# A feed-forward opening with two products of the second pair moved up, its row tiles turned inside the product ahead, and the first difference made in PSUM

**Profiler page.** One profiled execution on the slowest core, in us unless ns is written; L12 is line 12 of the kernel. 1 busy time (PEld: TensorE's weight loads), 2 busy tenths in 40 slices (PEclk: granted clock), 3 DMA queues, 4 the chain that ended last, 5 costly groups with the idle time before them and its releaser, 6 DMA issues. The chain is left out here.

```text
span 2701.6 us, 39695 instructions
## 1 busy us (share of the span) xinstructions
PE 2652.9 (98%) x14131; PEld 2263.2 (84%) x14131; DVE 2126.0 (79%) x2430; ACT 1434.2 (53%) x1814; POOL 308.2 (11%) x387
## 2 busy tenths in 40 slices
PE   8999999999999999999979999999999999999997
PEld 7888888888888888888868888888888888888886
DVE  7788888888666554433678898898989989898898
ACT  4365555555644332223565656656666665656663
POOL 1000000000011010000000112212121221212110
PEclk9999999999999999999999999999999999999999
DMA  5344444445634334445635679889897988979785
GB/s 183 116 144 128 144 128 139 133 132 160 203 102 131 92 133 140 140 140 178 211 93 165 203 188 206 175 216 204 188 200 192 204 179 214 195 186 210 187 200 190
DMA packets 473020, 450.62 MB, mean 167 GB/s; under 512 B 15314, under 2 KB 359510, under 8 KB 470632
## 3 DMA queue, kind: packets, MB, share of 16 engines
q1 hardware_dynamic: 417240, 329.30, 39.6%
q0 software_dynamic: 45328, 101.38, 20.7%
q10 hardware_dynamic: 10368, 18.88, 1.8%
HBM read 346.73 MB, written 102.76 MB: 166 GB/s over the span
## 5 line engine op out<-in xcount | busy, mean ns | idle before, releaser
L1863 ACT CAST cell_parts<-cells 128x1024 fp32r<-128x1024 f32 x325 | 342.0, 1052 | 316.3 <-PE ps L1390 129.5
L2841 DVE TENSOR_TENSOR cell_parts<-cells,cell_parts 128x1024 fp32r<-128x1024 f32 x314 | 383.4, 1221 | 78.7 <-ACT cell_parts L1863 78.5
L1322 PE MATMUL ps<-hl,cell_parts 128*128 128x512 f32 x1408 | 353.1, 393 | 2.8 <-ACT hl L1847 1.6
L2198 POOL DMA_DIRECT2D down_products<-arena x252 | 216.7, 980 | 838.8 <-ACT arena L1914 815.1
L1322 PEld LDWEIGHTS ps<-hl,cell_parts 128*128 128x128 f32 x1408 | 260.1, 189 | 54.3 <-ACT hl L1847 1.8
L2232 DVE TENSOR_TENSOR w_lo<-raw,w_hi 128x2048 fp32r<-128x2048 f32 x68 | 155.7, 2290 | 149.9 <-ACT w_hi L1494 146.2
L1322 PE MATMUL ps<-h_t,cell_parts 128*128 128x512 f32 x1056 | 265.0, 393 | 3.7 <-issue 2.6
L1322 PEld LDWEIGHTS ps<-h_t,cell_parts 128*128 128x128 f32 x1056 | 194.6, 189 | 42.7 <-issue 3.0
L1390 PE MATMUL ps<-cell_parts,act_rows_parts 128*128 128x512 f32 x560 | 221.1, 395 | 0.0
L1388 PE MATMUL ps<-cell_parts,act_parts 128*128 128x512 f32 x560 | 220.9, 395 | 0.0
L1494 ACT CAST w_hi<-raw 128x2048 fp32r<-128x2048 f32 x69 | 131.7, 1908 | 151.1 <-PE ps L943 107.4
(11 more groups left out here) (373 smaller groups left out, 5513.6 us busy)
## 6 DMA issues: line engine op xcount, KB each, us to landing
down_products<-arena POOLq DMA_DIRECT2D x280, 256.0 KB, 5.5
quads<-in_w_in SPq DMA_DIRECT2D x116, 512.0 KB, 4.1
cells<-in_ffn_w_down SPq DMA_DIRECT2D x80, 512.0 KB, 6.3
cells<-in_ffn_w_gate SPq DMA_DIRECT2D x77, 512.0 KB, 6.2
cells<-in_ffn_w_up SPq DMA_DIRECT2D x66, 512.0 KB, 6.8
arena<-in_ffn_w_down SPq DMA_DIRECT2D x64, 512.0 KB, 5.6
raw<-in_w_in SPq DMA_DIRECT2D x30, 1024.0 KB, 5.6
raw<-in_w_out SPq DMA_DIRECT2D x24, 1024.0 KB, 5.0
```

What stands on the lines that cost most here:

```text
L1322: return pe.matmul(ps[:, bank, :], part_hi[:, j, :], h[:, j, :, :].rearrange("p r t -> p (r t)"), start=opens, stop=(j == HALF - 1), skip_ ...
L1863: act.copy(hi_cells[hi_slot(i, pos)], cell_rows[cell_of(i, source)]).then_inc(op_hi_ready, 1)
L2198: pool.dma_start(dst, src, accum_op=ALU.add).then_inc(acc_added[s], 16)
L2841: dve.tensor_tensor(cell_lo[cell_of(i, source if apart is None else apart)], cell_rows[cell_of(i, source)], f32(hi_cells[hi_slot(i, pos)]) ...
```

**Old kernel.**

| what | value |
|---|---|
| median of 3 runs | 2704.67 us (2704.16 to 2704.77) |
| profiled execution, its own time | 2703.2 us |
| its span in the profile | 2701.6 us |
| TensorE matmul busy (PE) | 2652.9 us (98%) |
| VectorE busy (DVE) | 2126.0 us (79%) |
| ScalarE busy (ACT) | 1434.2 us (53%) |
| mean granted TensorE clock | 0.995 |
| chain that ended last | PE 45%, DVE 2%, issue 1%, ACT 1% |

**Computes.**

```python
mix_out = jnp.einsum("btd,de->bte", merged, w_out[l])
x = x + rms_norm(mix_out, norm_mix_post[l])
h = rms_norm(x, norm_ffn_pre[l])
gate = causal_dwconv(jnp.einsum("btd,df->btf", h, ffn_w_gate[l]), ffn_conv_w[l], ffn_conv_b[l])
up = jnp.einsum("btd,df->btf", h, ffn_w_up[l])
ffn_out = jnp.einsum("btf,fd->btd", jax.nn.gelu(gate, approximate=True) * up, ffn_w_down[l])
x = x + rms_norm(ffn_out, norm_ffn_post[l])
```

**Modification.** The products (1, G1) and (1, G2) of the second pair go from behind the opening to its third and fourth place, and (1, G5) to its ninth; their weight rows are loaded early into free space (`early_rows`), with their low parts beside them (`early_lo`). The order of the turned operands becomes G1, G2, G5, G3, G6, G7, G4 in place of G1, G2, G3, G7, G5, G6, G4. The operand of G5, a difference of two left halves, is no longer made by VectorE: the lower left half is turned, and two matmuls per bank with a negated identity subtract the high and the low part of the already turned G1 operand in PSUM. Turns and their `less_hi` steps are placed in the middle of products or between their high and low half (`middle`, `between`). The remaining sums of products of the first pair go back to the scheme that the later pairs use, and the two taps of the convolution and one gelu move up. The orders of ScalarE's, VectorE's and SP's work in the opening follow. Bank, cell and semaphore bookkeeping is left out here.

```diff
-OPENING = [(0, q) for q in (G1, G2, G3, G7, G5, G6, G4)]
+OPENING = [(0, G1), (0, G2), (1, G1), (1, G2), (0, G5), (0, G3), (0, G6), (0, G7), (1, G5), (0, G4)]
 HALF_TIME = [(2, G1), (2, G5), (2, G6), (2, G2), (2, G7), (2, G3), (0, D7), (2, G4), (1, D7),
              (3, G1), (3, G5), (3, G6), (3, G2), (3, G7), (3, G3), (0, D1), (3, G4), (1, D1)]
-FIRST = OPENING + [(1, q) for q in (G1, G2, G5, G6, G7, G3, G4)] + HALF_TIME
+FIRST = OPENING + [(1, q) for q in (G6, G7, G3, G4)] + HALF_TIME
...
-TURNS = (G1, G1, G2, G2, G3, G3, G7, G7, G5, G5, G6, G6, G4, G4)
+TURNS = (G1, G1, G2, G2, G5, G5, G3, G3, G6, G6, G7, G7, G4, G4)
...
+        early_rows, early_lo = ({q: t[:, 12288 + Q * k:12288 + Q * (k + 1)] for k, q in enumerate((G1, G2))} for t in (h_rows, hl_flat))
...
@@ -740,6 +746,10 @@
             load_quad(0, 0, A21)
             load_quad(0, 0, A22)
             store_x1(2)
+            sp.wait_ge(unit_done, ALL_OUT)
+            for k, q in enumerate((G1, G2)):
+                sp.dma_start(early_rows[q].rearrange("p (j n) -> p j n", j=HALF), w_up_d[:, HALF * k:HALF * (k + 1), 0:P])\
+                    .then_inc(read_back[3], 16)
             store_x1(3)
 
...
@@ -1251,30 +1264,34 @@
                     pe.wait_ge(o_evac, 4 + 14)
                 elif r == 4:
                     pe.wait_ge(o_evac, 4 + 16)
-                elif r == 11:
-                    pe.wait_ge(product_copied, copied(0, 0, G5))
                 if q in (G1, G2):
                     pe.wait_ge(xn_ready, 2 + TT + n + 1)
                     rows = x_rows[:, n, LEFT if q == G1 else RIGHT]
+                elif q == G5:
+                    pe.wait_ge(xn_left, 2 + n + 1)
+                    rows = x_rows[:, 2 + n, LEFT]
                 elif q == G3:
                     pe.wait_ge(xn_ready, 2 + TT + 2 + n + 1)
                     rows = x_rows[:, 2 + n, RIGHT]
+                elif q == G6:
+                    pe.wait_ge(h_summed, T_OPS + 2 + 2 * n)
+                    rows = x_rows[:, n, LEFT]
                 elif q == G7:
-                    pe.wait_ge(h_summed, T_OPS + 1 + n)
+                    pe.wait_ge(h_summed, T_OPS + 1 + 2 * n)
                     rows = rows_t3[:, n, :]
-                elif q == G5:
-                    pe.wait_ge(h_summed, T_OPS + 3 + n)
-                    rows = rows_t1[:, n, :]
-                elif q == G6:
+                else:
                     pe.wait_ge(h_summed, T_OPS + 5 + n)
-                    rows = x_rows[:, n, LEFT]
-                else:
-                    pe.wait_ge(h_summed, T_OPS + 7 + n)
                     rows = x_rows[:, n, RIGHT]
                 for j in range(HALF):
 
                     mm = pe.matmul(ps[:, TURN_BANKS[r] + j // 4, (j % 4) * P:(j % 4 + 1) * P], rows[:, j * P:(j + 1) * P],
                                    ident[:, :], start=(j % 4 == 0), stop=False, is_transpose=True, skip_group_check=True)
+                if q == G5:
+                    for b in range(2):
+                        for part in range(2):
+                            mm = pe.matmul(ps[:, TURN_BANKS[r] + b, :], neg_ident[:, :],
+                                           h_of[G1][:, 4 * b:4 * b + 4, part, n * P:(n + 1) * P], start=False, stop=False,
+                                           skip_group_check=True)
                 mm.then_inc(turned2, 1)
...
@@ -1327,12 +1345,14 @@
                                      skip_group_check=True)
 
                 pe.wait_ge(op_hi_ready, o + 1)
-                opens = q in (G1, G5, G2) or (opening(i, x) and q in (G3, G7))
-                if opening(i, x) or pos % 2 == 0:
+                opens = q in (G1, G5, G2)
+                if opening(i, x) or early(i, x, q) or pos % 2 == 0:
                     for j in range(HALF):
                         by_hi(j, opens and j == 0)
-                    for r in turned_between:
-                        less_hi(r)
+                        if j == HALF // 2 - 1 and middle is not None:
+                            middle()
+                    if between is not None:
+                        between()
                     pe.wait_ge(op_lo_ready, o + 1)
                     for j in range(HALF):
...
@@ -1400,39 +1415,46 @@
             def need(count):
                 pe.wait_ge(h_op_lo, T_OPS + count)
 
-            def first_product(pos, turned_between=()):
-                times_h(0, 0, TURNS[2 * pos], pos, OPENING_BANKS[pos], turned_between)
+            def first_product(pos, between=None, middle=None):
+                x, q = OPENING[pos]
+                times_h(0, x, q, pos, OPENING_BANKS[pos], between, middle)
+
+            def turns(*rows):
+                def turned():
+                    for turn, r in rows:
+                        turn(r)
+                return turned
 
             need(3)
-            first_product(0, (3,))
+            first_product(0, middle=turns((less_hi, 3)))
             need(4)
             first_product(1)
-            for r in range(4, 6):
-                turn_pieces(r)
-                less_hi(r)
+            first_product(2, turns((turn_pieces, 4)))
+            less_hi(4)
+            turn_pieces(5)
             turn_pieces(6)
+            first_product(3, middle=turns((less_hi, 5), (less_hi, 6)))
             turn_pieces(7)
+            turn_pieces(8)
             need(6)
-            first_product(2, (6, 7))
-            turn_pieces(8)
-            turn_pieces(9)
+            product(0, 0, G5, 4, turns((less_hi, 8), (turn_pieces, 9)), turns((less_hi, 7)))
+            turn_pieces(10)
+            less_hi(9)
             need(8)
-            first_product(3, (8, 9))
-            turn_pieces(10)
+            product(0, 0, G3, 5)
+            turn_pieces(11)
+            less_hi(10)
             need(10)
-            first_product(4, (10,))
-            turn_pieces(11)
+            product(0, 0, G6, 6, middle=turns((less_hi, 11)))
             turn_pieces(12)
-            less_hi(11)
+            turn_pieces(13)
+            need(12)
+            product(0, 0, G7, 7)
             less_hi(12)
-            need(12)
-            pe.wait_ge(product_copied, copied(0, 0, G1))
-            first_product(5)
-            turn_pieces(13)
             less_hi(13)
+            product(0, 1, G5, 8)
             need(14)
-            pe.wait_ge(product_copied, copied(0, 0, G6))
-            first_product(6)
+            product(0, 0, G4, 9)
             ff_step(0, len(OPENING))
             with pe.Fori(1, LAST) as i:
...
@@ -1856,30 +1880,31 @@
                 else:
                     act.wait_ge(op_done, ops_before(i) + pos - 2)
                 source = source_of(x, q)
-                if q in (G1, G2, G4, D1, D2, D3):
+                if early(i, x, q):
+                    act.wait_ge(read_back[3], 32)
+                elif q in (G1, G2, G4, D1, D2, D3):
                     act.wait_ge(*landed(i, source))
                 else:
                     act.wait_ge(weights_summed, summed(i, sum_of(x, q)))
-                act.copy(hi_cells[hi_slot(i, pos)], cell_rows[cell_of(i, source)]).then_inc(op_hi_ready, 1)
+                rows = early_rows[q] if early(i, x, q) else cell_rows[cell_of(i, source)]
+                act.copy(hi_cells[hi_slot(i, pos)], rows).then_inc(op_hi_ready, 1)
 
             def keep_product(i, p, q, bank):
...
@@ -1974,44 +1999,51 @@
                 pieces_rest(r)
             out_half_squares(3, 0)
             hi(0, 0)
+            hi(0, 1)
             out_half_squares(3, 1)
             pieces_hi(3)
-            hi(0, 1)
+            pieces_rest(3)
             x1_square(2)
-            pieces_rest(3)
+            hi(0, 2)
             x1_square(3)
             keep_product(0, 0, G1, 4)
-            for r in range(4, 6):
-                pieces_hi(r)
-                if r == 5:
-                    hi(0, 2)
-                pieces_rest(r)
+            hi(0, 3)
+            pieces_hi(4)
+            hi(0, 4)
+            pieces_rest(4)
+            pieces_hi(5)
             pieces_hi(6)
+            pieces_rest(5)
+            hi(0, 5)
+            pieces_rest(6)
             pieces_hi(7)
-            hi(0, 3)
-            pieces_rest(6)
+            pieces_hi(8)
             pieces_rest(7)
-            pieces_hi(8)
+            pieces_rest(8)
             pieces_hi(9)
-            hi(0, 4)
-            pieces_rest(8)
+            keep_product(0, 0, G5, 6)
+            hi(0, 6)
+            hi(0, 7)
             pieces_rest(9)
             pieces_hi(10)
-            hi(0, 5)
-            keep_product(0, 0, G5, 3)
+            pieces_hi(11)
             pieces_rest(10)
-            pieces_hi(11)
+            pieces_rest(11)
+            keep_product(0, 0, G6, 4)
+            hi(0, 8)
             pieces_hi(12)
-            pieces_rest(11)
+            first_tap(0, 0, 0)
+            pieces_hi(13)
+            hi(0, 9)
             pieces_rest(12)
-            hi(0, 6)
-            pieces_hi(13)
             pieces_rest(13)
```

(181 more changed lines are left out.)

14 lines of the change are left out of this document (6 added, 8 removed).

**Outcome.** Faster: a run takes 0.71% less time than it did.

The kernel took 2685.34 us (median, 2682.72 to 2687.70) against 2704.41 us before: ratio 0.9929, 95% interval 0.9916 to 0.9941, or 19.1 us less. The span of the profiled execution fell from 2701.6 to 2682.1 us.

What follows compares the result with a forecast made beforehand. The prediction took the stretch as bound by a ping-pong between TensorE, VectorE and ScalarE, not one engine alone. Idle -14.5, clock -3 and added matmuls +2.1 gave about -15.4 us: 2689 us, range 2681 to 2700.

Steps and rivals of the forecast that it cites:

- about 20 us idle: TensorE between 1350 and 1437 us: 19.9 of 87 us stand idle, of which about 14.5 us were expected to go.
- The eight added matmuls: TensorE gains eight 512-column matmuls; four took 1.07 us, so 2.1 us are added.
- A steadier clock: Gives back some 3 us more: 16 transposes took 3.65 us after the long stop and 1.91 us later.
- The 5.41 us stop: TensorE's stop ahead of the third operand's transposes, waiting for a VectorE difference; filled with two second-pair products, gone nearly whole.
- The 4.50 us stop: TensorE's stop ahead of a second-pair product, expected to go nearly whole.
- the other waits: The rest of TensorE's 19.9 us idle beside the 5.41 and 4.50 us stops; half of it was to go.
- turns the left and right rows without a VectorE difference: Named as part of what the change does between 1350 and 1437 us; given no size of its own.
- The way to a slower kernel: Two extra weight loads, 6.8 us or more each, hold ScalarE's casts; old stops return, some 2713 us; slower: 0.04.
- The bound from VectorE's work: VectorE was busy 60.8 of the 87 us, so the stretch cannot shrink by much more than 25 us.

**Why the prediction was right, and where it was wrong.**

The forecast was 2689 us, 15.4 us faster, in a range of 2681 to 2700; the kernel took 2685.3 us, 19.1 us faster. TensorE's idle time in the feed-forward opening fell from 21.2 to 6.1 us, in a stretch (from the fourth turn to the product (2,G2)) that shrank from 92.5 to 72.0 us, and with it went the slow clock behind the stops. The main cause is not the one that the forecast put first: with the moved products, the turns inside products and the difference in PSUM all undone, 12.5 of these 20.5 us were still gained, by what was left of the change: the new order of the work on TensorE, VectorE and ScalarE, with the earlier taps and gelu and the first pair's sums.

**The sum, term by term.** Of about 20 us idle (19.9 in the forecast's window, 21.2 in the stretch), 14.5 were forecast to go; 15.1 went. The eight added matmuls were put at 2.1 us; in the trace each group of four takes 1.01 us from its start to the next instruction's, 2.0 us in all. A steadier clock was put at 3 us, and this is the mis-sized term: TensorE's busy time fell by 5.4 us with 2.0 us of work added, so its other rows became 7.4 us shorter. The sum is -15.1 - 7.4 + 2.0 = -20.5 us in the stretch; 1.1 us came back as waits later on.

When the three longest stops of the kernel before were filled with useless matmuls, every wait staying, the clock stayed at 1.00, that is at 2.4 GHz, and the kernel was some 3.8 us faster, its stretch 3.4 us shorter. The page "TensorE: Matmul & The Clock Gate" of the Trainium skill, section "What's actually happening", says that "the default state is throttled, and activity releases the throttle"; the filled stops agree with it, with a granted clock of 1.00 in place of 0.93. In that run TensorE's own rows became five to six us shorter (an estimate: 79.1 us busy, some 13 of them fillers, against 71.3 before), so the clock makes up most of the 7.4 us. Only 3.4 us of it shortened the stretch while the waits stood. That the rest counted in the changed kernel because those waits are gone there is an inference; no run shows it by itself.

**Which stops would go.** The 5.41 us stop ahead of the turns of G7 (the fourth turned operand, where the forecast named the third) went whole, as forecast. The 4.50 us stop ahead of (1,G7) did not go "nearly whole": 2.76 us are left, waiting for the copy of (1,G6). The total came right partly by luck, because the other waits fell from 11.3 us (21.2 - 5.41 - 4.50) to 3.3 us (6.1 - 2.76), where half was forecast to go.

**The reason given for it was only partly right.** The forecast credited the moved products with filling the first stop. Put back behind the first pair, they cost 5.0 us of the stretch, and no 5.41 us stop came back but one of 2.31 us. With the turns put outside the products the stretch grew by 7.2 us; with both undone by 6.8 us, no more than with the turns alone, since some turns and corrections hide inside the moved products. Making the first difference in PSUM, which the forecast named beside them, is worth 1.6 us of the stretch. With all three undone, the stretch was still 80.6 us, and with the third moved product, (1,G5), back as well, 80.1 us. That kernel took 2691.6 us, 0.47% less than the kernel before. So 12.5 of the 20.5 us came with what was left: the order of the turned operands, of the turns against the products, and of ScalarE's and VectorE's lists, with their banks, the earlier taps and gelu, and the first pair's sums in the later pairs' scheme. The forecast gave none of these a term; it came nearest with "turns the left and right rows without a VectorE difference".

**What the order does.** The trace of the kernel before shows what held its first stop. The VectorE rows just ahead of it:

```profile
1357.68 1.28 DVE L2808 SCALAR_TENSOR_TENSOR arena<-arena,small 128x1024 f32<-128x1024 f32 x1
1358.87 2.54 DVE L2831 TENSOR_TENSOR cells<-cells 128x1024 f32<-128x1024 f32 x2
1362.57 1.22 DVE L2841 TENSOR_TENSOR cell_parts<-cells,cell_parts 128x1024 fp32r<-128x1024 f32 x1 [1.17 <-ACT cell_parts L1863]
1363.72 2.35 DVE L2985 TENSOR_TENSOR arena<-arena 128x1024 f32<-128x1024 f32 x2
```

The first row makes the last half of h that the difference (the last row) needs. Behind it in the list stand two weight sums, a wait of 1.17 us for a cast and a low part, so that the difference begins 4.8 us later, and TensorE's turns of it at 1365.08. In the new order the turns there use halves of h as they are, or a difference made right behind its half, so no turn waits at that point for this difference. The stop ahead of (1,G7) is of another kind, as ScalarE's rows in the kernel before show:

```profile
1414.50 0.63 ACT L1892 ACTIVATE arena<-arena 128x512 f32<-128x512 f32 x1 [1.59 <-DVE arena L2883]
1415.04 1.03 ACT L1863 CAST cell_parts<-cells 128x1024 fp32r<-128x1024 f32 x1
1415.97 0.58 ACT L1878 COPY arena<-ps 128x512 f32<-128x512 f32 x1
```

(1,G6) ended at 1412.1 us, but its copy stood behind half of the gelu, which waited 1.59 us for VectorE's taps, and behind a weight cast. In the changed kernel the taps come earlier, and only two casts stand between that product and its copy:

```profile
1395.03 1.99 ACT L1890 CAST cell_parts<-cells 128x1024 fp32r<-128x1024 f32 x2
1396.92 0.58 ACT L1903 COPY arena<-ps 128x512 f32<-128x512 f32 x1
```

In the run with the four parts undone (the three, and (1,G5)), the first product behind (0,G2) starts 1.7 us later after the stretch's start than before, but more turns are done by then, and the nine products from there to (1,G6) take 34.0 us in place of 43.7. What lies behind (1,G6), where no turn is left, takes 20.9 in place of 25.4 us: the stop is 1.62 us in place of 4.50, and the rows behind it run at a clock of 1.00 in place of 0.93. So 4.4 of the 12.5 us are won at that copy and not at the turns. VectorE's waits for ScalarE's weight casts, 16.7 us before, are 6.0 us there and 2.0 us in the changed kernel. That is what the traces show. None of these orders was undone alone, nor the earlier taps and gelu, the sums, or the bank of G5's product, which a later turn had to wait for before; how the 12.5 us divide among them stays open.

**The way to a slower kernel.** It had the extra weight loads hold up ScalarE's casts by a whole landing of 6.8 us. The mechanism is there, but small: the cast waited 1.78 us for the load and (1,G1) 1.16 us for the cast. The bound from VectorE's work, no more than some 25 us, was not reached: VectorE is busy 60.5 of the 72.0 us left.

**What to carry to other kernels.**

Where several engines hand small pieces to each other in fixed lists, look first at what stands in a list ahead of the piece that another engine waits for: here the new orders, with the earlier taps and gelu, were worth 12.5 us, and the more visible moves 8.0 us together. Parts that hide in one another must be undone together as well as singly: 5.0 and 7.2 us alone were 6.8 us together. And price a stop with the slow rows behind it, but not in full: the useless matmuls in the stops made TensorE's rows five to six us shorter (an estimate), and 3.4 us of that reached the length of the stretch.

**What the runs showed of the hardware that was not expected.**

The same stop of 2.76 us ahead of the same product had full-speed rows behind it in the changed kernel (8 matmuls in 1.22 us, the next 16 in 3.82) and with the difference back on VectorE (1.21 and 3.82), and slow ones with the turns outside the products (2.08 and 4.53 us); the length of a stop alone did not decide it. Each is one execution. In the kernel before, a stop of 2.58 us was followed by slow rows too, 8 matmuls in 3.34 us against some 2.1 at full clock.
